# A trunk layer on eight cores: split of h and half of r_conv, later scan outputs, another order in the tail

**Profiler page.** One profiled execution on the slowest core, in us unless ns is written; L12 is line 12 of the kernel. 1 busy time (PEld: TensorE's weight loads), 2 busy tenths in 40 slices (PEclk: granted clock), 3 DMA queues, 4 the chain that ended last, 5 costly groups with the idle time before them and its releaser, 6 DMA issues.

```text
span 220.4 us, 3799 instructions; the slowest of 8 cores (219.5 to 220.4 us)
## 1 busy us (share of the span) xinstructions
PE 208.4 (95%) x1434; PEld 175.9 (80%) x1434; DVE 188.1 (85%) x471; ACT 87.9 (40%) x144; POOL 1.8 (1%) x8
## 2 busy tenths in 40 slices
PE   8999999999999999999999999999999999968950
PEld 8988888889999997444549998999998887756950
DVE  0788989999992999999999999737799989989954
ACT  2683878403638313101010101023639564977130
POOL 1000000100000000000000000000000000000000
PEclk9999999999999999999999999999999999999995
DMA  6999999999999379899978999999999999970002
GB/s 166 318 324 299 303 334 328 342 330 327 335 317 298 110 226 271 226 291 312 300 238 273 262 282 276 325 270 280 320 344 333 332 341 335 305 262 10 0 0 95
DMA packets 16722, 58.63 MB, mean 266 GB/s; under 512 B 1856, under 2 KB 1984, under 8 KB 16704
## 3 DMA queue, kind: packets, MB, share of 16 engines
q1 hardware_dynamic: 16560, 58.13, 84.2%
q10 hardware_dynamic: 144, 0.26, 0.4%
HBM read 57.86 MB, written 0.52 MB: 265 GB/s over the span
## 4 chain that ended last, share of the span: by engine, by line
PE 60%; DVE 31%; ACT 4%; issue 3%; DVEq 0%; POOL 0%; ACTq 0%; POOLq 0%
PE banks L1273 18%; PE banks L1245 8%; PE banks L1247 8%; PE banks L1246 8%; DVE rot L1018 5%; DVE rot L687 5%; DVE tree L687 4%; PE banks L1242 4%; PE banks L1312 3%; PE banks L1318 3%; PE banks L1315 3%; ACT ring_hi L480 3%; PE banks L1344 2%; PE banks L1360 1%; DVE s_i L1038 1%
## 5 line engine op out<-in xcount | busy, mean ns | idle before, releaser
L1273 PEld LDWEIGHTS banks<-hx,raw 128*128 128x128 f32 x576 | 65.0, 191 | 1.1 <-issue 0.9
L1273 PE MATMUL banks<-hx,raw 128*128 128x128 f32 (+1 forms) x576 | 65.7, 275 | 0.0
L687 DVE TENSOR_TENSOR ring_lo<-raw,ring_hi 128x1024 fp32r<-128x1024 f32 (+1 forms) x41 | 45.1, 1129 | 1.1 <-ACT ring_hi L480 0.6
L480 ACT ACTIVATE ring_hi<-raw 128x1024 fp32r<-128x1024 f32 (+1 forms) x41 | 38.5, 979 | 11.9 <-DMA raw<-in_w_units 7.7
L1285 PE MATMUL banks<-raw,hx 128*128 128x512 f32 x64 | 28.3, 597 | 0.0
L1285 PEld LDWEIGHTS banks<-raw,hx 128*128 128x128 f32 x64 | 11.9, 190 | 14.3 <-issue 14.1
L536 ACT ACTIVATE gelu_part<-gelu_part 128x128 f32<-128x128 f32 x4 | 1.2, 309 | 35.0 <-DVE gelu_part L1069 35.0
L1245 PE MATMUL banks<-wu_hi,ring_hi 128*128 128x512 f32 x32 | 12.6, 392 | 0.0
L1247 PE MATMUL banks<-wu_hi,ring_lo 128*128 128x512 f32 x32 | 12.5, 390 | 0.0
L1246 PE MATMUL banks<-wu_lo,ring_hi 128*128 128x512 f32 x32 | 12.5, 389 | 0.0
L1018 DVE TENSOR_TENSOR_SCAN rot<-small,rot 128x128 f32<-128x128 f32 x32 | 12.4, 462 | 0.0
(11 more groups left out here) (185 smaller groups left out, 360.7 us busy)
## 6 DMA issues: line engine op xcount, KB each, us to landing
raw<-in_w_units SPq DMA_DIRECT2D x87, 512.0 KB, 10.1
rows_x<-in_x_rows SPq DMA_DIRECT2D x8, 512.0 KB, 16.3
raw<-in_x_blocks SPq DMA_DIRECT2D x4, 512.0 KB, 18.3
raw<-in_x_slabs SPq DMA_DIRECT2D x3, 512.0 KB, 9.4
hx<-in_x_ext SPq DMA_DIRECT2D x1, 520.0 KB, 20.9
b_c<-in_b_blk SPq DMA_DIRECT2D x1, 512.0 KB, 5.2
post_row<-in_post_norm SPq DMA_DIRECT2D x1, 512.0 KB, 6.6
ple_row<-in_ple_norm SPq DMA_DIRECT2D x1, 512.0 KB, 8.9
```

The source lines that it names most:

```text
L480: S.activation(hi[:, cols], raw_piece(piece), ACT.Copy).then_inc(hi_done, 1)
L687: return V.tensor_tensor(o, a, b, op)
L1273: last = M.matmul(o[:, cols], w[:, at_k:at_k + P], moving(k), start=(k == 0), stop=(k == k_count - 1))
```

**Starting point.**

| | before |
|---|---|
| time, median of 3 runs (lowest to highest) | 221.87 us (221.82 to 222.01) |
| the profiled execution: its own time, its span | 222.18 us, 220.4 us |
| TensorE (PE) busy | 208.4 us, 95% of the span |
| weight loads (PEld) busy | 175.9 us, 80% |
| VectorE (DVE) busy | 188.1 us, 85% |
| ScalarE (ACT) busy | 87.9 us, 40% |
| DMA | 58.63 MB, 266 GB/s |
| chain that ended last, by engine | PE 60%, DVE 31%, ACT 4%, issue 3% |

**Task.**

```python
for i in range(DEPTH):                       # DEPTH = 1
    h = rms_norm(x, pre_norm[i])
    proj = jnp.einsum('bld,de->ble', h, w_in[i])
    u_ssm, g_ssm, xc, bc, cc, g_conv, r_ssm, r_conv = jnp.split(proj, split_pts, axis=-1)
    # A: diagonal state-space scan, 32 groups x 16 channels x 64 complex states
    y = s5_ssm(u_ssm, a_re[i], a_im[i], log_step[i], b_re[i], b_im[i], c_re[i], c_im[i], d_skip[i])
    y = jax.nn.gelu(y)
    y = y * jax.nn.sigmoid(jnp.einsum('blc,ce->ble', y, w_glu[i]) + b_glu[i])
    y = y * jax.nn.silu(g_ssm)
    y_a = jnp.einsum('blc,cd->bld', y, w_ssm_out[i])
    # B: gated convolution over 3 positions
    z = bc * causal_dwconv(cc * xc, conv_w[i])
    z = z * jax.nn.silu(g_conv)
    y_b = jnp.einsum('blc,cd->bld', z, w_conv_out[i])
    merged = jax.nn.sigmoid(r_ssm) * y_a + jax.nn.sigmoid(r_conv) * y_b
    o = jnp.einsum('bld,de->ble', merged, w_o[i])
    x = x + rms_norm(o, post_norm[i])
    e = jnp.einsum('blk,kd->bld', p[i], w_ple[i]) * jax.nn.sigmoid(
        jnp.einsum('bld,de->ble', x, w_ple_gate[i]))
    x = x + rms_norm(e, ple_norm[i])
```

**Change tried.**

- r_conv, first half (4 units of weights): from float32 products to three products of high and low parts. ScalarE writes `hx_hi` and the high parts of the 4 units, between its copies of v; VectorE writes `hx_lo` ahead of `c_blocks`, the low parts of three units behind it and that of the fourth between the halves of the combine.
- Each of the four scan outputs stands two units later in TensorE's order.
- The last tap of the convolution moves from VectorE to ScalarE, and products and taps change order.
- Tail: the low part of the gate's first unit stands ahead of the first norm; the inverse root of one column takes two steps, the first of higher order, in place of three; x1 goes in parts of 256, 256 and 512 columns; the low part of gate unit 1 stands behind two parts of `xt_lo`; the output is stored in parts of 512, 384 and 128 columns.

```diff
+EARLY_SPLIT = natural("rc", 0, D)
...
+    RMS_SCALE = 0.375
...
+    BANKS += [(("x1_t", 0), (5,)), (("x1_t", 1), (6,)), (("x1_t", 2), (1,)), (("gate", 0), (7,)), (("gate", 1), (4,)), (("gate", 2), (0,))]
...
+    X_PARTS = [slice(0, 2 * P), slice(2 * P, 4 * P), slice(4 * P, D)]
+    OUT_PARTS = [slice(0, HALF), slice(HALF, D - P), slice(D - P, D)]
     PARTS = [slice(0, HALF), slice(HALF, HALF + HALF // 2), slice(HALF + HALF // 2, D)]
...
+    PIECES += [(u, None) for u in EARLY_SPLIT]
...
+        hx_hi = at("hx_hi", 80, [P, KD, NT], f32r)
+        hx_lo = at("hx_lo", 84, [P, KD, NT], f32r)
+        early_hi = ring_hi[0:3] + [at("early_hi", 168, [P, 1024], f32r)]
+        early_lo = ring_lo[0:3] + [at("early_lo", 172, [P, 1024], f32r)]
...
+            if u in EARLY_SPLIT:
+                return early_hi[u[2]][:], early_lo[u[2]][:]
...
-                    if before[0] in SPLIT:
+                    if before[0] in SPLIT or before in EARLY_SPLIT:
                         wait_lo(sp, before)
...
-            for half in range(2):
-                sp.wait_ge(out_ready, half + 1)
-                sp.dma_start(out[:, half_cols(half)], e_val[:, half_cols(half)]).then_inc(out_stored, 16)
-            sp.wait_ge(out_stored, 32)
+            for part, cols in enumerate(OUT_PARTS):
+                sp.wait_ge(out_ready, part + 1)
+                sp.dma_start(out[:, cols], e_val[:, cols]).then_inc(out_stored, 16)
+            sp.wait_ge(out_stored, 16 * len(OUT_PARTS))
...
+                    elif u in EARLY_SPLIT:
+                        wait_used(act, ("x", NPRIOR))
+                        wait_side(act, ("e_t", G // 4 - 1))
                     else:
                         n = tail_units.index(u)
                         if n >= TAIL_RING:
                             wait_used(act, tail_units[n - TAIL_RING])
                         else:
-                            wait_used(act, ("x", NPRIOR))
+                            wait_used(act, EARLY_SPLIT[-1])
                             if n >= RING:
                                 wait_side(act, ("out", KS - 1))
                     S.activation(hi[:, cols], raw_piece(piece), ACT.Copy).then_inc(hi_done, 1)
...
+            def transposed_hi(part):
+                job, cols = ("x1_t", part), X_PARTS[part]
                 wait_side(act, job)
-                S.activation(flat(xt_hi[:, half_tiles(half)]), ps(job), ACT.Copy).then_inc(xt_hi_done, 1)
+                S.activation(flat(xt_hi[:])[:, cols], ps(job)[:, 0:cols.stop - cols.start], ACT.Copy).then_inc(xt_hi_done, 1)
...
+            def last_tap(pair):
+                act.wait_ge(columns_loaded, 16)
+                act.wait_ge(prod_ready, pair + 1)
+                for ct in (2 * pair, 2 * pair + 1):
+                    last = S.activation(cv[:, ct, :], xcs[:, ct, HALO:TX], ACT.Copy, scale=tap_c[:, 2, ct:ct + 1])
+                last.then_inc(tap_done, 1)
...
             S.activation(flat(u_f[:]), ps(("u_t", 0)), ACT.Copy).then_inc(u_f_ready, 1)
+            act.wait_ge(hx_ready, 1)
+            wait_used(act, ("x", NPRIOR))
+            S.activation(hx_hi[:], hx[:, :, HALO:TX], ACT.Copy).then_inc(hx_hi_done, 1)
             for b in range(8):
                 powers_out(b)
             for b in range(8):
                 v_out(b)
+                if b % 2:
+                    hi_upto((EARLY_SPLIT[b // 2], None))
             silu_gc(1)
             wait_main(act, ("gs", 0))
             S.activation(flat(sgs[:]), ps(("gs", 0)), ACT.Silu).then_inc(sgs_ready, 1)
...
             xc_copy(0)
+            last_tap(0)
             xc_copy(1)
             conv_hi(0)
+            last_tap(1)
+            conv_hi(1)
             hi_tail("co", 0, 0)
-            conv_hi(1)
+            xc_copy(2)
             hi_tail("co", 0, 1)
-            xc_copy(2)
+            last_tap(2)
             hi_tail("co", 0, 2)
+            conv_hi(2)
             xc_copy(3)
             hi_tail("co", 0, 3)
-            conv_hi(2)
+            last_tap(3)
             hi_tail("so", 0, 0)
             conv_hi(3)
             hi_tail("so", 0, 1)
...
             merged_hi(1)
-            hi_tail("gate", 0, 1)
+            hi_tail("ple", 1, 0)
...
             square_o(0)
+            hi_tail("gate", 0, 0)
             square_o(1)
-            hi_tail("gate", 1, 0)
-            transposed_hi(0)
-            transposed_hi(1)
+            hi_tail("gate", 0, 2)
+            for part in range(len(X_PARTS)):
+                transposed_hi(part)
             hi_tail("gate", 1, 3)
...
+            def inverse_rms_column(o, ss, more):
+                a, b, c = va[:, 0:1], vb[:, 0:1], vb[:, 1:2]
+                yield ts(a, ss, more, ALU.add, 1.0 / D, ALU.mult)
+                ts(o.bitcast(i32), a.bitcast(i32), -0.5, ALU.mult, 1597463007.0, ALU.add)
+                yield ts(c, a, -0.5 * RMS_SCALE * RMS_SCALE, ALU.mult)
+                yield stt(b, o, a, o, ALU.mult, ALU.mult)
+                yield stt(b, b, -10.0 / 3.0, b, ALU.add, ALU.mult)
+                yield stt(o, b, 5.0, o, ALU.add, ALU.mult)
+                yield stt(b, o, c, o, ALU.mult, ALU.mult)
+                yield stt(o, b, 1.5, o, ALU.add, ALU.mult)
...
                 V.tensor_tensor(xcs[:, k, :], product, xcs[:, k, :], ALU.mult).then_inc(prod_ready, 1)
+            def conv_taps(pair):
+                k = slice(2 * pair, 2 * pair + 2)
                 dve.wait_ge(prod_ready, pair + 1)
-                for ct in (2 * pair, 2 * pair + 1):
-                    last = mark(ts(cv[:, ct, :], xcs[:, ct, 2:TX], tap_c[:, 2, ct:ct + 1], ALU.mult))
+                dve.wait_ge(tap_done, pair + 1)
+                last = None
                 for tap in (1, 0):
-                    after(last)
+                    if last:
+                        after(last)
                     for ct in (2 * pair, 2 * pair + 1):
                         last = mark(stt(cv[:, ct, :], xcs[:, ct, tap:tap + NT], tap_c[:, tap, ct:ct + 1], cv[:, ct, :],
                                         ALU.mult, ALU.add))
...
+            dve.wait_ge(hx_hi_done, 1)
+            V.tensor_tensor(hx_lo[:], hx[:, :, HALO:TX], hx_hi[:].bitcast(f32), ALU.subtract).then_inc(hx_split, 1)
             c_blocks()
+            lo_tail(*EARLY_SPLIT[2])
             for half in range(2):
+                if half == 1:
+                    lo_tail(*EARLY_SPLIT[3])
                 pairs = slice(PAIRS // 2 * half, PAIRS // 2 * (half + 1))
                 dve.wait_ge(v_ready, G // 8 * (half + 1))
...
-            link(tt(sgs[:], y1[:], sgs[:], ALU.mult))
             def conv_lo(pair):
                 k = slice(2 * pair, 2 * pair + 2)
                 dve.wait_ge(cv_hi_done, pair + 1)
                 V.tensor_tensor(cv_lo[:, k], cv[:, k], cv_hi[:, k].bitcast(f32), ALU.subtract).then_inc(cv_ready, 1)
-            conv(0)
-            conv(1)
+            conv_product(0)
+            link(tt(sgs[:], y1[:], sgs[:], ALU.mult))
+            conv_taps(0)
+            conv_product(1)
             conv_lo(0)
+            conv_taps(1)
             lo_tail("co", 0, 0)
             conv_lo(1)
             lo_tail("co", 0, 1)
-            conv(2)
+            conv_product(2)
             lo_tail("co", 0, 2)
+            conv_taps(2)
             conv_lo(2)
+            conv_product(3)
             lo_tail("co", 0, 3)
-            conv(3)
+            conv_taps(3)
             lo_tail("so", 0, 0)
             conv_lo(3)
             lo_tail("so", 0, 1)
...
+            def transposed_lo(part):
+                dve.wait_ge(xt_hi_done, part + 1)
+                cols = X_PARTS[part]
+                V.tensor_tensor(flat(xt_lo[:])[:, cols], ps(("x1_t", part))[:, 0:cols.stop - cols.start],
+                                flat(xt_hi[:])[:, cols].bitcast(f32), ALU.subtract).then_inc(xt_ready, 1)
...
             merged_lo(1)
-            lo_tail("ple", 1, 0)
+            lo_tail("gate", 0, 0)
...
+                V.scalar_tensor_tensor(out=og[:, cols], in0=ps(("wo", half)), scalar=RMS_SCALE, in1=post_row[:, cols],
+                                       op0=ALU.mult, op1=ALU.mult).then_inc(og_ready, 1)
+            def residual(part):
+                cols = X_PARTS[part]
+                dve.wait_ge(og_ready, cols.start // HALF + 1)
                 V.scalar_tensor_tensor(out=x1[:, cols], in0=og[:, cols], scalar=rstd_o[:], in1=x_own[:, cols],
                                        op0=ALU.mult, op1=ALU.add).then_inc(x1_ready, 1)
...
             normed_product(0)
             first_half(osq_done, ssq_o)
-            lo_tail("gate", 0, 0)
             dve.wait_ge(osq_done, 2)
-            run(inverse_rms(rstd_o[:], ssq_o[:, 0:1], va[:, 0:1], vb[:, 0:1], ssq_o[:, 1:2]), second_product())
-            residual(0)
-            residual(1)
-            dve.wait_ge(x1_ready, 2)
-            lo_tail("gate", 0, 1)
+            run(inverse_rms_column(rstd_o[:], ssq_o[:, 0:1], ssq_o[:, 1:2]), second_product())
```

(76 more changed lines are left out.)

**After the run.** Change in run time: +4.2%.

The changed kernel takes 231.65 us (median of 5 runs, 231.24 to 232.09) against 222.01 us for the kernel before on the same occasion (221.82 to 225.29): 1.042 times as long, interval 1.036 to 1.048. The profiled execution took 231.4 us. Since the cause lies in TensorE's clock, the granted clock is told core by core here.

The account below looks back on a forecast made before the run. TensorE and VectorE's chain of waits were both taken to bound the stretch to the last scan output. 221.9 + 1.9 (later scan output) - 0.5 (tail) = 223.3 us; forecast 223.2, range 219.9 to 224.4 us, slower 0.60.

Parts of the forecast that it names:

- The step that failed: At the last scan output: scan 5.6 us later, two moved units forgive 3.7, so TensorE comes out 1.9 us later.
- The strongest way to the other side: Ahead of the scan: low parts fit VectorE's idle 4.28 us, delay under 3.5 us, time about 219.9 us; faster 0.28.
- The split: First half of r_conv: 8 fp32 products become three split products each, saving TensorE 1.5 us, lost in its wait.
- VectorE's combine of the earlier states: Ahead of the scan: low parts waiting for ScalarE's high parts start the combine about 4.5 us later than at 71.41.
- The tail: After the scan: shorter inverse root, earlier transposes mostly spent waiting for gate low parts, smaller last store; 0.5 us gained.

**Why the prediction was wrong.**

The prediction was 223.2 us, slower, by a sum of waits and work at one clock. The direction came true, the size did not: 231.65 us.

1. **Main cause: the clock, which the sum took as constant.** TensorE now waits 1.63 us at the last scan output. On six of the eight cores of the profiled execution it restarts at a granted clock of 1.00, falls to 0.81 between 4.5 and 5.5 us later and stays there until the end of its work. Those take 229.0 to 229.6 us, where a core that had the same wait and kept 1.00 takes 220.6 us: some 8.7 us on a core. Of the 9.6 us by which the kernel's time grew, the fall is about 7.4 us. That is an estimate, since the changed kernel takes 224.3 us with the wait filled and took 224.19 us in the one of its ten runs, on another chip, in which no core fell. With the wait alone put into the kernel before, by two spare VectorE products of 1.4 us in all, the kernel went from 221.75 to 232.51 us with the same fall, in each of four runs, where 13 runs without it had none. With the wait filled by seven spare products in the changed kernel no core fell, and it took 224.29 us; with the last output moved two units later no core fell either, at 225.08 us. With the split taken out and the rest of the change left in, it took 221.62 us, without a fall. These four kernels ran on one chip between runs of the kernel before that all kept their clock; the changed kernel itself was not run on that chip. That it would have fallen there is concluded from the kernel before with the wait alone.

2. **The step that failed** was that TensorE comes out of the last scan output 1.9 us later, and that this delay is all the wait costs. The time of everything behind it was taken over from the kernel before, at its clock, and no reason was given for that. The wait was in the sum (the kernel before waited 0.3 us at this point), and what it does to the clock was not. The strongest way to the other side that the prediction named was a shorter delay; it named no way for the time to end far above its range, which ended at 224.4 us. Nothing in the trace of the kernel before shows the fall: its one wait of TensorE over 1 us between the start and the end of the gate, 1.85 us in the tail, was followed by 1.00.

3. **The terms of the sum were near.** The split saves 1.4 us (7.0 to 5.6; 1.5 was said, though 8 x 0.18 is 1.44). VectorE's combine of the earlier states starts 3.8 us later (4.5 was said), since ScalarE's high parts came a little sooner; with the fourth low part of weights, about 1.2 us, the last scan output is 4.90 us later (5.6 was said). Less the 3.65 us of the two units of weights that now stand ahead of it, TensorE comes out of it 1.25 us late (1.9 was said). All three low parts ahead of the combine did wait for ScalarE, by 1.62, 0.59 and 0.58 us, as the prediction read from ScalarE's order. The terms add up to 223.3 us, and 223.2 was forecast; nothing hangs on it.

4. **The tail** gives 0.45 us on the core that kept its clock (0.5 was said): its last scan output is 4.80 us later (139.53 against 134.73), so 1.15 us late past the two units, and its span ends 0.7 us late. Part of the gain is made and lost again: the transposes start only 0.90 us late (199.02 against 198.12), but, as predicted, the earlier start is spent waiting for the gate's low parts, and VectorE starts on the gate's result 1.29 us late (209.27 against 207.98). What remains is made behind that point, 0.25 us of it by the shorter second inverse root (1.84 to 1.59 us). In the kernel's time it can't be told from noise: the new tail and convolution alone brought 221.62 us against 221.75.

5. **What is left without the fall** is 224.3 us, 2.5 us over the kernel before. Four of its cores took 220.3 to 220.7 us, about 1 us more than the cores of the kernel before (219.5 us in the middle), which is the later scan. The slowest core of that run had stood at 0.50, the level of 1.2 GHz, for a few us behind each of two other waits of 1.5 to 1.7 us, and took 222.5 us: the stretch near 110 us cost it about 1.5 us, that in the tail, where TensorE waits for VectorE's low parts anyway, 0.3 us. The time is the slowest of eight cores, so it pays for such a stretch when one core has it. It is not the only such cost: in the changed kernel's profile a core that was granted 1.00 up to the gate's end still took 223.9 us, with waits of 0.7 and 0.9 us for weights early on and of 1.5 us for the scan branch's low part. That filling all three waits would take the 2.5 us back was not shown in a time.

6. **Open:** why a wait of the same length 31 us earlier brings no 0.81 (1.66 us at the second half of the scan's inputs), whether one core's wait would do it or only that of all eight at nearly the same time, why two or four cores kept 1.00 behind the same wait in seven of nine runs, and what decides between chips. On two other chips cores fell to 0.81 in the kernel before too (246.67 and 247.14 us). In the changed kernel there, one core fell between 14 and 20 us with TensorE busy throughout, and cores that still had 1.00 went through the change's wait without a fall.

The Trainium skill, page "TensorE: Matmul & The Clock Gate", section "Seeing it yourself", tells of a third level beside the two: a peak-current limit that grants a whole die 13/16 of the clock once three of its cores run dense products. The level agrees with the 0.81 of the rows. That it takes the whole die does not: cores 4 and 5 kept 1.00 beside 6 and 7, which fell, and the kernel before ran eight busy cores on one chip in 13 runs with no mean clock under 0.98.

**What to carry to other kernels.**

When a change moves work between engines in a program that keeps TensorE busy on all cores, price a new wait of TensorE not only by its length: here 1.6 us of waiting was followed by a lower clock that cost 8.7 us on each core that fell, on one chip and not on every one. Look at the granted clock of every core before reading any row of waits, and take the core that kept its clock to judge the change itself. Spare products of real data in such a wait went with a kept clock here, in four runs of four on one chip; on another chip cores fell all the same, long before that wait.

**What the runs showed of the hardware.**

- A granted clock of 0.81 beside 0.50 and 1.00, not for a whole die but for pairs of neighbouring cores: in the changed kernel's five first runs 28 of 40 cores fell, always both of 0 and 1, 2 and 3, 4 and 5, or 6 and 7; all other runs kept to these pairs too.
- Once fallen, a core stays there for long, and not for good: a core of the changed kernel stood at 0.81 from 20 to 170 us with TensorE busy throughout, and was back at 1.00 at about 174 us, still under load. The 17 other cores that fell as early came back between 174 and 177 us too, and the ten that fell near 60 us came back between 217 and 220 us.
- Chips differ: the kernel before took 221.75 us on one chip and 247.14 us on another, where its cores that kept 1.00 still took 218.3 to 220.4 us.
- At 0.81 the changed kernel was the faster one on a chip where both fell: cores 6 and 7, when they fell early, took 241.3 to 242.9 us, against 243.5 to 244.9 us in the kernel before. The likely reason is that TensorE's own work counts there: on core 6 it was busy in every us from 20 to 170 and had no wait at the last scan output, and the seven spare products, which fill a wait elsewhere, brought the kernel from 243.99 to 245.93 us.
